# The inverse inside the recurrence is carried as its transpose and turned back by transposes, and the input tiles are prepared one at a time

## The diff under test

In the first two levels of the recurrence the product that gave X and the identity product that opened its sum are gone; X is now XT copied out of PSUM, turned by four transposes, and copied out again. AbT is turned at the start instead of in level 2, the rate products stand before level 1, the rows of bt and kd are turned in level 2, and the right side is begun in level 3. In the first stage each tile of rows is scaled, turned and copied by itself; the first weights are asked for after the first tile; tiles 1 to 3 are turned between the first projection jobs.

```diff
 def rwkv_pe(pe):
-                turned(3, 0, pairs_of(W["bt"]))
-                turned(3, 1, pairs_of(W["kd"])).then_inc(sem("rows_done"), 1)
+                if g < 11:
+                    lora_products(g + 1)
                 if g:
                     pe.wait_ge(sem("s_summed"), g)
                 two_products(1, "kd", g).then_inc(sem("ak_done"), 1)
+                pe.wait_ge(sem("at_ready"), g + 1)
+                pe.wait_ge(sem("vn_ready"), g + 1)
                 pe.wait_ge(sem("x0_ready"), g + 1)
-                turned(2, 0, pairs_of(W["X"])).then_inc(sem("xt_done"), 1)
+                turned(2, 1, pairs_of(W["AbT"]))
+                turned(2, 0, pairs_of(W["X"]), opens=False).then_inc(sem("xt_done"), 1)
...
                     if lv == 1:
-                        if g < 11:
-                            pe.wait_ge(sem("rows_ready"), 2 * g + 2)
-                            lora_products(g + 1)
                         pe.wait_ge(sem("ak_ready"), g + 1)
-                        opened(1, 0, W["X"])
                     if lv == 2:
...
+                        turned(3, 0, pairs_of(W["bt"]))
+                        turned(3, 1, pairs_of(W["kd"])).then_inc(sem("rows_done"), 1)
+                    if lv == 3:
+                        pe.wait_ge(sem("rows_ready"), 2 * g + 2)
                         product(3, 0, B, A, split(W["AakT"], B), whole(W["vN"], B), clear="bank")\
                             .then_inc(sem("r1_begun"), 1)
-                    if lv == 3:
...
                         product(3, 0, A, A, al_of(g), split(W["S"], A), clear="no").then_inc(sem("r1_done"), 1)
                     pe.wait_ge(sem("z_ready"), 4 * g + lv)
-                    if lv < 3:
-                        product(1, 0, A, B, whole(W["XT"], A), split(W["Z"], A), clear="no")\
-                            .then_inc(sem("x_done"), 1)
-                    if lv == 2:
-                        turned(2, 1, pairs_of(W["AbT"]), opens=False)
...
                     product(2, 0, A, A, split(W["Z"], A), whole(W["XT"], A), clear="no", by_direction=True)\
                         .then_inc(sem("xt_done"), 1)
+                    if lv < 3:
+                        pe.wait_ge(sem("xt_ready"), 5 * g + lv + 2)
+                        turned(1, 0, pairs_of(W["XT"])).then_inc(sem("x_done"), 1)
 ScalarE, the recurrence
                 for lv in range(1, 4):
+                    act.wait_ge(sem("xt_done"), 4 * g + lv + 1)
+                    act.activation(both("XT"), pair(2, 0), ACT.Copy).then_inc(sem("xt_ready"), 1)
                     if lv < 3:
                         act.wait_ge(sem("x_done"), 2 * g + lv)
                         act.activation(both("X"), pair(1, 0), ACT.Copy).then_inc(sem("x_ready"), 1)
-                    act.wait_ge(sem("xt_done"), 4 * g + lv + 1)
-                    act.activation(both("XT"), pair(2, 0), ACT.Copy).then_inc(sem("xt_ready"), 1)
                     if lv == 2:
+                        act.wait_ge(sem("rows_done"), g + 1)
+                        for d in range(2):
+                            act.activation(bkN[:, d], bank(6 + d)..., ACT.Copy).then_inc(sem("rows_ready"), 1)
 TensorE, the first stage
+            def turn_x(t, A):
+                pe.wait_ge(sem("x_scaled"), t + 2)
+                for k in range(KT):
+                    mm = pe.transpose(bank(A + k // 4, k % 4 * P, P), xin[:, t, k * P:k * P + P], ident)
+                mm.then_inc(sem("x_turned"), 1)
...
+            def tiles_in(name, i):
+                if (name, i) == ("cqkv", 1):
+                    turn_x(1, 6)
+                if (name, i) == ("ada", 0):
+                    turn_x(2, 6)
+                if (name, i) == ("cqkv", 2):
+                    pe.wait_ge(sem("slot_dve"), emptied(0)[1])
+                    turn_x(3, 0)
+                if name == "cqkv":
+                    pe.wait_ge(sem("xT_act"), i + 1)
+                    pe.wait_ge(sem("xT_dve"), i + 2)
-            phase_end(pe)
-            jobs_pe(pe, PROJ1)
+            jobs_pe(pe, PROJ1, tiles_in)
```

More of the change, by code:

```diff
@@ L61 @@
 NVEC = _at
-(LOAD, PROJ1, FOX, MLAPREP, MLA, OUT1, MOD, PROJ2, QTURN, GQA, RWKV, RWPOST, OUT2, ROUTE, EXPERTS,
- FINAL) = range(16)
+(LOAD, FIRST, PROJ1, FOX, MLAPREP, MLA, OUT1, MOD, PROJ2, QTURN, GQA, RWKV, RWPOST, OUT2, ROUTE, EXPERTS,
+ FINAL) = range(17)
 N_SCAN = 26
@@ L68 @@
     ("const", NCONST, LOAD, FINAL), ("vec", NVEC, LOAD, FINAL), ("small", 608, LOAD, FINAL),
-    ("xin", 5 * D, LOAD, LOAD), ("junk", D, LOAD, MOD), ("junk2", D, FINAL, FINAL),
+    ("xin", 5 * D, LOAD, FIRST), ("junk", D, LOAD, MOD), ("junk2", D, FINAL, FINAL),
     ("xT", KT * 528, LOAD, PROJ1),
@@ L72 @@
     ("cum", 528, PROJ1, FOX), ("fox_cum", 528, PROJ1, PROJ1), ("fgate", 4 * 512, PROJ1, FOX), ("mgate", 4 * 512, PROJ1, MLA),
-    ("cqkv", 5 * 424, PROJ1, PROJ1), ("mixT", 8 * SEQ, FOX, MOD),
+    ("cqkv", 5 * 424, LOAD, PROJ1), ("mixT", 8 * SEQ, FOX, MOD),
     ("prob", 4 * 640, PROJ1, FOX), ("probT", 4 * 640, FOX, FOX), ("mprob", 4 * 640, MLAPREP, MLA),
@@ L81 @@
     ("ytmp", 2 * D, OUT1, MOD),
-    ("mod", 96, PROJ1, FINAL), ("csil", 256, LOAD, PROJ1), ("adarow", 2 * 512, PROJ1, PROJ1), ("ctx", 2 * D, MLA, MOD), ("lnx", 6 * D, OUT1, MOD),
+    ("mod", 96, LOAD, FINAL), ("csil", 256, LOAD, PROJ1), ("adarow", 2 * 512, LOAD, PROJ1), ("ctx", 2 * D, MLA, MOD), ("lnx", 6 * D, OUT1, MOD),
     ("hT", KT * TOK2, OUT1, PROJ2),
@@ L205 @@
     "dve_stage": (
-        "small_clear csil_clear xs_var mvar_ready flog_ready cq_scaled hs0_var hs1_var ys0_var hs2_var ys1_var hs3_var "
+        "small_clear csil_clear x4_var x0_var x1_var x2_var x3_var mvar_ready flog_ready cq_scaled hs0_var hs1_var ys0_var hs2_var ys1_var hs3_var "
         "ys2_var hs4_var ys3_var hs5_var gvar_ready kkn_ready "
@@ L365, in _ @@
             sp.dma_start(xin[0:META, 4, :], w["meta"]).then_inc(sem("x_loaded4"), 16)
-            for t in range(4):
-                sp.dma_start(xin[:, t, :], w["x"][0, t * P:(t + 1) * P, :]).then_inc(sem(f"x_loaded{t}"), 16)
+            sp.dma_start(xin[:, 0, :], w["x"][0, 0:P, :]).then_inc(sem("x_loaded0"), 16)
             for i, (src, k, n) in enumerate(units[:U_EXP]):
+                if i == 1:
+                    for t in range(1, 4):
+                        sp.dma_start(xin[:, t, :], w["x"][0, t * P:(t + 1) * P, :]).then_inc(sem(f"x_loaded{t}"), 16)
                 if i == RING:
@@ L383, in _ @@
                 else:
-                    sp.wait_ge(sem("phase_left"), 4 * 8)
+                    sp.wait_ge(sem("phase_left"), 4 * 7)
                 sp.dma_start(unit(U_EXP + x), src).then_inc(loaded(U_EXP + x)[0], 16)
@@ L666, in job_matmuls @@
             elif name == "ada":
+                pe.wait_ge(sem("csil_ready"), 1)
                 u = unit(FIRST_OF_UNIT[(name, i)])
@@ L1087, in rwkv_pe @@
                 two_products(1, "kd", g).then_inc(sem("ak_done"), 1)
+                pe.wait_ge(sem("at_ready"), g + 1)
+                pe.wait_ge(sem("vn_ready"), g + 1)
                 pe.wait_ge(sem("x0_ready"), g + 1)
-                pe.wait_ge(sem("vn_ready"), g + 1)
-                turned(2, 0, pairs_of(W["X"])).then_inc(sem("xt_done"), 1)
-                pe.wait_ge(sem("at_ready"), g + 1)
+                turned(2, 1, pairs_of(W["AbT"]))
+                turned(2, 0, pairs_of(W["X"]), opens=False).then_inc(sem("xt_done"), 1)
+                if lat:
+                    pe.wait_ge(sem("rb_ready"), g - 3)
                 for lv in range(1, 4):
@@ L1094, in rwkv_pe @@
                         pe.wait_ge(sem("x_ready"), 2 * g + lv - 1)
-                    product(0, 0, B, A, whole(W["AbT"], B), (whole if lv == 1 else split)(W["X"], B))\
+                    product(0, 0, B, A, whole(W["AbT"], B), whole(W["X"], B))\
                         .then_inc(sem("z_done"), 1)
                     if lv == 1:
-                        if g < 11:
-                            pe.wait_ge(sem("rows_ready"), 2 * g + 2)
-                            lora_products(g + 1)
                         pe.wait_ge(sem("ak_ready"), g + 1)
-                        opened(1, 0, W["X"])
                     if lv == 2:
@@ L1105, in rwkv_pe @@
                             pe.wait_ge(sem("z_in"), g + 2)
-                        else:
-                            pe.wait_ge(sem("rows_ready"), 2 * g + 2)
+                        turned(3, 0, pairs_of(W["bt"]))
+                        turned(3, 1, pairs_of(W["kd"])).then_inc(sem("rows_done"), 1)
+                    if lv == 3:
+                        pe.wait_ge(sem("rows_ready"), 2 * g + 2)
                         product(3, 0, B, A, split(W["AakT"], B), whole(W["vN"], B), clear="bank")\
                             .then_inc(sem("r1_begun"), 1)
-                    if lv == 3:
                         pe.wait_ge(sem("r1_begun"), g + 1)
@@ L1115, in rwkv_pe @@
                     pe.wait_ge(sem("z_ready"), 4 * g + lv)
-                    pe.wait_ge(sem("xt_ready"), 5 * g + (1, 2, 4)[lv - 1])
```

(95 more changed lines are left out.)

## The computation

```python
def _rmsnorm(x, g):
    xf = x.astype(jnp.float32)
    r = lax.rsqrt(jnp.mean(xf * xf, axis=-1, keepdims=True) + EPS)
    return (xf * r * g.astype(jnp.float32)).astype(x.dtype)
...
    h = _rmsnorm(x, norm_pre)
    proj = h @ w_in
...
def wkv7_scan(r, decay, k, v, a, b, s0, reverse, return_y):
    def step(s, inp):
        rt, wt, kt, vt, at, bt = inp
        sa = jnp.einsum('bhvk,bhk->bhv', s, at)
        s = s * wt[:, :, None, :] + sa[..., None] * bt[:, :, None, :] + vt[..., None] * kt[:, :, None, :]
        y = jnp.einsum('bhvk,bhk->bhv', s, rt) if return_y else None
        return s, y
```

## Where the time went without the edit

| | before |
|---|---|
| median of 3 | 1720.23 us (1719.38 to 1720.39) |
| profiled execution / its span | 1722.22 us / 1720.4 us |
| TensorE matmul busy | 1532.1 us (89%) |
| VectorE busy | 677.4 us (39%) |
| ScalarE busy | 437.3 us (25%) |
| mean granted TensorE clock | 0.961 |
| first and last start of L1014 (the products of the recurrence) | 749.6 and 1061.3 us |

### Profiler output for the unedited kernel

One profiled execution on the slowest core, in us unless ns is written; L12 is line 12 of the kernel. 1 busy time (PEld: TensorE's weight loads), 2 busy tenths in 40 slices (PEclk: granted clock), 3 DMA queues, 4 the chain that ended last, 5 costly groups with the idle time before them and its releaser, 6 DMA issues. The chain is left out here.

```text
span 1720.4 us, 34561 instructions
## 1 busy us (share of the span) xinstructions
PE 1532.1 (89%) x15449; PEld 915.7 (53%) x15449; DVE 677.4 (39%) x1258; ACT 437.3 (25%) x947; POOL 160.3 (9%) x189
## 2 busy tenths in 40 slices
PE   5999999799999999968888886983999999999993
PEld 3445658475645555757777785443534434443431
DVE  2112025555424736744445545386131221222125
ACT  3120134352200015545454552111101101000101
POOL 3000001310001110032232330000000000000000
PEclk9999999899999998989999999995999999999997
DMA  7445530320321121000000000502699999999981
GB/s 258 147 148 213 195 111 2 79 86 13 137 73 49 49 98 47 2 2 4 3 4 4 4 4 3 222 6 92 270 427 413 409 425 406 401 426 410 403 357 73
DMA packets 48867, 278.47 MB, mean 162 GB/s; under 512 B 3784, under 2 KB 7112, under 8 KB 35920
## 3 DMA queue, kind: packets, MB, share of 16 engines
q1 hardware_dynamic: 45440, 261.96, 38.2%
q10 hardware_dynamic: 1728, 8.45, 1.2%
q0 software_dynamic: 1552, 5.85, 1.0%
HBM read 272.04 MB, written 4.19 MB: 161 GB/s over the span
## 5 line engine op out<-in xcount | busy, mean ns | idle before, releaser
L1014 PE MATMUL PS<-arena 64*64 64x64 f32 x7680 | 184.0, 222 | 34.4 <-ACT arena L1751 20.6
L1014 PEld LDWEIGHTS PS<-arena 64*64 64x64 f32 x7680 | 169.2, 134 | 52.8 <-ACT arena L1751 21.2
L1212 PE MATMUL PS<-ring,arena 128*64 128x512 f32 x288 | 128.3, 595 | 1.1 <-DVE arena L2172 1.1
L1214 PE MATMUL PS<-ring,arena 128*64 128x512 f32 x288 | 128.6, 595 | 0.0
L719 PE MATMUL PS<-arena,ring 128*128 128x512 f32 (+1 forms) x368 | 127.6, 509 | 0.0
L664 PE MATMUL PS<-ring,arena 128*128 128x512 f32 (+1 forms) x256 | 109.9, 588 | 2.5 <-ACTq L317 2.5
L757 ACT ACTIVATE arena<-PS 128x512 f32<-128x512 f32 (+3 forms) x76 | 34.8, 485 | 272.2 <-PE PS L719 112.6
L719 PEld LDWEIGHTS PS<-arena,ring 128*128 128x128 f32 x368 | 69.8, 190 | 57.7 <-issue 54.0
L1212 PE MATMUL PS<-arena 128*64 128x512 f32 x224 | 99.9, 595 | 0.0
L1214 PE MATMUL PS<-arena 128*64 128x512 f32 x224 | 99.8, 595 | 0.0
L586 DVE TENSOR_REDUCE arena<-PS 128x1 f32<-128x768 f32 (+4 forms) x96 | 62.8, 656 | 87.7 <-PE PS L494 36.0
(11 more groups left out here) (343 smaller groups left out, 2583.0 us busy)
## 6 DMA issues: line engine op xcount, KB each, us to landing
ring<-exp_w_gate SPq DMA_DIRECT2D x18, 2048.0 KB, 14.6
ring<-exp_w_up SPq DMA_DIRECT2D x18, 2048.0 KB, 10.6
ring<-exp_w_down SPq DMA_DIRECT2D x18, 2048.0 KB, 15.3
arena<-exp_w_gate SPq DMA_DIRECT2D x14, 2048.0 KB, 15.9
arena<-exp_w_up SPq DMA_DIRECT2D x14, 2048.0 KB, 12.2
arena<-exp_w_down SPq DMA_DIRECT2D x14, 2048.0 KB, 15.1
ring<-w_ada SPq DMA_DIRECT2D x12, 2048.0 KB, 12.9
ring<-w_in SPq DMA_DIRECT2D x9, 2048.0 KB, 14.8
```

What stands on the lines that cost most here:

```text
L1014: mm = pe.matmul(PS[i * 64:i * 64 + 64, lo:lo + 64], lhs(d, j, q), rhs(d, j, q), start=clear == "each" or clear == "bank" and (at, i) not ...
L1212: pe.matmul(bank(c, 0, 512, (0, 64)), x, unit(u)[:, k, c * 512:c * 512 + 512], start=(n == 0 and k == 0), stop=(n == 1 and k == 3))
L1214: mm = pe.matmul(bank(c, 0, 512, (64, 128)), x, unit(u + 1)[:, k, c * 512:c * 512 + 512], start=(n == 0 and k == 0), stop=(n == 1 and k == 3))
```

## Forecast, written ahead of the run

In the recurrence TensorE, working in order, was taken to set the end, with a longer chain of hops to VectorE and ScalarE. 1720.2 - 9 (first stage) + 27 (recurrence) gave about 1738 us, range 1723 to 1751.

## Measured

Run time went up by 1.5%.

The changed kernel takes 1745.94 us (median of 4, 1745.6 to 1749.14) against 1720.31 us (1719.38 to 1722.28): ratio 1.0152, 95% interval 1.0134 to 1.0169. It is slower by about 25.6 us.

A forecast was written before the change was run, and what follows sets the result against it.

The forecast's parts named there:

- The main cause: Recurrence, two levels per group: product, copy, turn, copy with nothing between to hide the copies; about 2.7 us exposed with hops.
- The two smaller waits: Recurrence: level 1 no longer hides its mask behind the rate products; level 3's right side waits for copies of the rows.
- The saving on TensorE: Recurrence, per group: an identity product and two X products removed, two turns added; TensorE's work falls by about 1.1 us.
- The loss per group: Recurrence: the third XT copy comes 2.3 to 2.7 us later in each group; about 27 us lost over 12 groups.
- The first stage: Before the recurrence: first projection job begins near 14 us instead of 29.69; 9 us saved, lasting because projections keep TensorE busy.
- The way to the other side: Whole kernel: first stage keeps all 15 us, turns hidden, recurrence loses 1 us a group: 1717 us; faster by over 0.2%: 0.12.

## Looking back

### Why the prediction was right, and which of its terms were off

The prediction was 1738 us with 1723 to 1751, slower at 0.83; measured were 1745.94 us, 1.5% slower.

The main cause was named rightly. The change removes products that kept TensorE at work while ScalarE copied, and puts in their place a turn that needs two copies, one before and one behind it, with nothing to do meanwhile. The runs show it in two ways. TensorE's waits for the copy of XT ahead of the turn and for the copy of X behind it are 16.9 and 16.5 us, 24 times 0.7 us each; the first did not exist and the second was hidden. And the parts were run apart, always with the new first stage. With the whole recurrence as it was before the kernel took 1709.0 us. With X turned and every other product at its old place it took 1733.3 us: 24.3 us for the turning alone. With X by products as before and only the places of the other products changed it took 1714.9 us: 5.9 us. The two together cost 36.9 us, 6.7 us more than their sum. Of these, 2.7 us lie in the first group of the recurrence (34.55 us, where the parts add up to 31.82); where the rest lies is not shown.

The Trainium skill says of TensorE's transposes that the output goes to PSUM, so that a copy is needed after it (TensorE: Matmul & The Clock Gate, Part 4: PE-mode transpose; it names a VectorE copy, here ScalarE makes it). The trace agrees: each turn of 0.66 us is followed by a ScalarE copy of 0.60 us, and the next product starts 0.65 us after that copy began.

The two smaller waits that were named came too: TensorE's waits for the mask rose from 3.8 to 10.3 us, and those for the copies of the rows ahead of the right side are 3.4 us.

The saving on TensorE was a step that came out differently. About 1.1 us less work a group was counted, 13 us for twelve groups. TensorE's busy time stayed, 1531.4 against 1532.1 us for the whole kernel. With X turned and all else as before, where the clock is the same, it fell by 0.5 us in the second group, from 20.91 to 20.38. One reason shows in the rows: in the kernel before, the XT product was one of four that took 2.57 us in a run, 0.64 us each; between two waits it takes 1.15 us, since nothing runs under its end. In the changed kernel the half rate of the first group adds to the busy time too, 27.43 us there against 20.51 us in the second group.

The loss per group was put at 2.3 to 2.7 us, 27 us in all; twelve times these figures is 28 to 32 us, so the sum took less than its own working gave. In the context groups behind the first one the third copy of XT comes 18.15 us after the copy of AbT, before 15.4 us, so 2.75 us later, and a group takes 27.63 instead of 24.87 us. That term was right for an ordinary group. The products of the whole recurrence take 351.1 instead of 311.7 us, 39.4 us more. What the term left out is the first group, 34.55 instead of 26.25 us. Taking off the 2.76 us of an ordinary group, 5.5 us remain, in a stretch where the granted clock is 0.50 for about 19 us instead of 4. TensorE's idle time there is that of the second group, 7.12 us, and only its busy time is longer, so in the trace it is the half rate that makes this group long. Nine more products ahead of that group filled the wait before it but gave back only 2.6 us there; the clock fell later instead, the time at half rate stayed (23.8 against 22.7 us), and the kernel took 1747.4 us, within its spread the same. So no run shows the kernel without the half rate, and its price for the whole kernel stays open.

The first stage was put at 9 us gained. Alone it measured 12.4 us (1709.0 against 1721.5). The first projection began at 12.19 us, earlier than the 14 us forecast, and the turns and copies between the jobs took 4.1 of the 17.5 us that were won, leaving 13.4 us. The prediction was too careful there by 3.4 us and too mild on the recurrence by 9.9 us (36.9 against 27). The two errors partly cancelled. The sum was 7.9 us low, of which the last 1.4 us are rounding and the kernel before, which took 1721.5 us beside these runs.

The way to the other side that was named, 1717 us with the turns hidden and 1 us lost a group, did not come: nothing stood in the instruction stream between product and turn that could hide them, and TensorE waited 0.7 us ahead of each of the 24 turns and 0.7 us behind it.

### What to carry to other kernels

In a chain of small dependent products, count the engine changes on the chain before the instructions: a redundant product that runs on ready operands while another engine copies may cost less than the turn that replaces it. Here two waits of 0.7 us in each of two levels cost 24 us over twelve groups, though the number of matmuls fell by 720. When two changes come in one diff, run one with the other undone: the first stage alone was 12.4 us faster than the kernel before.

### What the runs showed of the hardware

- A product of the recurrence is 16 blocks of 64x64 by 64x64, recorded as 32 instructions. Standing alone it takes 0.69 us where the blocks use all four pairings of input half and output half of the partitions (the Z products), and 1.15 to 1.20 us where each block's output lies on the half of its input (the XT product, the later products).
- After the wait of 10.2 us ahead of the recurrence the granted clock is 0.50, the 1.2 GHz level. How long it lasted differed with the order of the products that follow: in the recurrence 4.7 us in the kernel before, 4.0 us with X turned at the old places, 11.4 us with the new places and the products, 22.7 us with both. In the last one TensorE is busy without a pause from 732.1 to 743.0 us, and the clock is 0.50 until 751.3 us. Which property of the order decides is not shown.
- With that wait filled but for 2.3 us, the clock was full until 734.7 us and then fell to 0.50 for 10.2 us, 0.7 us after the first product of the recurrence.
- In the changed kernel the clock also fell in the middle of the recurrence: once, near 1072 us, in its profiled execution, and four times in that of the one with the extra products, for 3.4 us each time, with no wait of TensorE over 0.9 us in the 10 us before. The profiled executions of the kernel before and of the three kernels with only a part of the change show no such fall.
